# Expert bounds read two experts ahead inside the block loop, and attention maps formed negated with inverse sums on GpSimd

### What is the reference?

```python
# layer 0 attention, 8 heads of 64
s = einsum(q, k) * HEAD_DIM ** -0.5
p = softmax(s, axis=-1)
o = einsum(p, v)

# layer 1 attention, 8 heads with two maps each
s = einsum(q, k) * C_HEAD_DIM ** -0.5
p = softmax(s + bias, axis=-1)
a = p[:, :, 0] - lam * p[:, :, 1]
o = einsum(a, v)

# experts: tokens sorted by expert, every expert padded to whole blocks
y_block = (silu(x_block @ w1[e]) * (x_block @ w3[e])) @ w2[e]
```

### Which lines change?

Three things change. First, the block bounds: an expert's loop gets its two bounds ready-made, and the bound after them is read inside the block loop, ahead of the last of the eight groups of the first product, once for every block. At the start of a run of experts two bounds are read ahead. Second, the queries are scaled by the negated factor, and the line of relative-position biases is negated, so that the scores come out negated; the row minimum is then the bias of the exponential as it is, which is taken with scale -1, and the small VectorE operation that negated the maximum is gone. In layer 1 the exponential of each map now waits for its own map's minimum, where it waited for both. Third, the inverse of the row sums, and in layer 1 its product with lambda and the other sum, are done by GpSimd (as a power of -1) instead of VectorE, one column at a time.

```diff
@@ -102,7 +102,7 @@
         neghalf = keep.take("neghalf", [P, TT])
-        tabw = keep.take("tabw", [P, 1])
+        negone = keep.take("negone", [P, 1])
         iotaT = CT[:, C_COLS["ropec"][0]:C_COLS["ropec"][0] + T]
@@ -191,7 +191,6 @@
         sm = Region(small_at, 8 * KB)
-        mx = sm.take("mx", [P, 64])
         nmx = sm.take("nmx", [P, 64])
@@ -248,7 +247,7 @@
         s_side, s_sidecp, s_line_st = sem("s_side"), sem("s_sidecp"), sem("s_line_st")
-        s_lam = sem("s_lam")
+        s_lam, s_negone = sem("s_lam"), sem("s_negone")
         s_sq, s_rstd, s_hn, s_htps, s_hi, s_lo = (sem(n) for n in ("s_sq", "s_rstd", "s_hn", "s_htps", "s_hi", "s_lo"))
@@ -266,8 +265,8 @@
         s_s = [sem("s_s0"), sem("s_s1")]
-        s_mx = [sem("s_mx0"), sem("s_mx1")]
-        s_nmx = [sem("s_nmx0"), sem("s_nmx1")]
+        s_mx = [None, sem("s_mx1")]
+        s_nmx = [sem("s_nmx0")]
         s_exp = [sem("s_exp0"), sem("s_exp1")]
@@ -832,10 +831,10 @@
                     return pe.snap(pe.value_load(blkI[0:1, at], min_val=0, max_val=NBLK))
-                def expert(e, b0, i=0):
+                def expert(e, b0, b1, i=0, ahead=True):
                     static = isinstance(i, int)
-                    b1 = block_start(e + 1, i)
+                    b2 = None
                     def wait_piece(j):
@@ -855,6 +854,8 @@
                                                      WU[slot_of(e, q // 2)][:, k, q % 2 * HH:q % 2 * HH + HH], start=k == 0, stop=k == KD - 1)
+                                if ahead and k == KD - 2:
+                                    b2 = block_start(e + 2, i)
                         last.then_inc(s_g1[l], 1)
@@ -877,17 +878,18 @@
                         token_sums(3)
-                    return b1
+                    return b1, b2
                 pe.wait_ge(s_xcp[l], 3)
...
                 with pe.Fori(0, NE // UNROLL) as i:
-                    start = block_start(0, i)
+                    bounds = block_start(0, i), block_start(1, i)
                     for e in range(UNROLL):
-                        start = expert(e, start, i)
-                start = block_start(NE // UNROLL * UNROLL)
-                for e in range(NE // UNROLL * UNROLL, NE):
-                    start = expert(e, start)
+                        bounds = expert(e, *bounds, i, e < UNROLL - 1)
+                rest = NE // UNROLL * UNROLL
+                bounds = block_start(rest), block_start(rest + 1)
+                for e in range(rest, NE):
+                    bounds = expert(e, *bounds, 0, e < NE - 1)
                 tot = pe.snap(pe.value_load(blkI[0:1, NE:NE + 1], min_val=NE, max_val=NBLK))
@@ -967,7 +969,7 @@
                     act.wait_ge(s_side, j + 1)
-                    act.activation(line[:, j * 512:j * 512 + 512], B[6 + j][0:8, :], ACT.Copy).then_inc(s_sidecp, 1)
+                    act.activation(line[:, j * 512:j * 512 + 512], B[6 + j][0:8, :], ACT.Copy, scale=-1.0).then_inc(s_sidecp, 1)
                 act.wait_ge(s_lam, 2)
@@ -996,7 +998,7 @@
                     act.wait_ge(s_qktr, j + 2)
-                    act.activation(qT0[:, j, :], bank[:, :], ACT.Copy).then_inc(s_qT, 1)
+                    act.activation(qT0[:, j, :], bank[:, :], ACT.Copy, scale=-HD ** -0.5).then_inc(s_qT, 1)
                 for j in range(3):
@@ -1014,7 +1016,7 @@
                             i = 2 * n + o
-                            act.activation(P0[:, n % 2, o, :], B[4 + 2 * (n % 2) + o][:, :], ACT.Exp, scale=HD ** -0.5, bias=nmx[:, i:i + 1],
+                            act.activation(P0[:, n % 2, o, :], B[4 + 2 * (n % 2) + o][:, :], ACT.Exp, scale=-1.0, bias=nmx[:, i:i + 1],
                                            accum_out=ssum[:, i:i + 1]).then_inc(s_exp[0], 1)
@@ -1049,7 +1051,7 @@
                         def mid():
-                            evacuate(6, lambda a, b: act.activation(qT1[:, a, :], b[:, :], ACT.Copy, scale=HD ** -0.5))
+                            evacuate(6, lambda a, b: act.activation(qT1[:, a, :], b[:, :], ACT.Copy, scale=-HD ** -0.5))
                     elif G == 9:
@@ -1069,9 +1071,9 @@
                     if n < N:
-                        act.wait_ge(s_nmx[1], n + 1)
                         for m in range(2):
-                            act.activation(Pm[:, n % 2, m, :], Pm[:, n % 2, m, :], ACT.Exp, bias=nmx[:, 2 * n % 64 + m:2 * n % 64 + m + 1],
+                            act.wait_ge(s_mx[1], 2 * n + m + 1)
+                            act.activation(Pm[:, n % 2, m, :], Pm[:, n % 2, m, :], ACT.Exp, scale=-1.0, bias=nmx[:, 2 * n % 64 + m:2 * n % 64 + m + 1],
                                            accum_out=ssum[:, 2 * n + m:2 * n + m + 1]).then_inc(s_exp[1], 1)
@@ -1308,8 +1310,6 @@
                     for i in (2 * m, 2 * m + 1):
-                        dve.wait_ge(s_exp[0], i + 1)
-                        dve.reciprocal(rsum[:, i:i + 1], ssum[:, i:i + 1]).then_inc(s_rs[0], 1)
                         dve.wait_ge(s_rs[0], i + 1)
@@ -1319,9 +1319,7 @@
                     dve.wait_ge(s_s[0], n + 1)
-                    dve.tensor_reduce(mx[:, 2 * n:2 * n + 2], BB[:, 4 + 2 * (n % 2):6 + 2 * (n % 2), :], AX, ALU.max).then_inc(s_mx[0], 1)
-                    dve.wait_ge(s_mx[0], n + 1)
-                    dve.tensor_scalar(nmx[:, 2 * n:2 * n + 2], mx[:, 2 * n:2 * n + 2], -HD ** -0.5, None, ALU.mult).then_inc(s_nmx[0], 1)
+                    dve.tensor_reduce(nmx[:, 2 * n:2 * n + 2], BB[:, 4 + 2 * (n % 2):6 + 2 * (n % 2), :], AX, ALU.min).then_inc(s_nmx[0], 1)
                     if n >= 1:
@@ -1343,7 +1341,7 @@
                 splits(7)
-                splits(8, lambda: evacuate(7, lambda a, b: dve.tensor_scalar(qT1[:, 4 + a, :], b[:, :], HD ** -0.5, None, ALU.mult)))
+                splits(8, lambda: evacuate(7, lambda a, b: dve.tensor_scalar(qT1[:, 4 + a, :], b[:, :], -HD ** -0.5, None, ALU.mult)))
                 splits(9)
@@ -1352,11 +1350,6 @@
                     i = 2 * m
-                    dve.wait_ge(s_exp[1], 2 * m + 2)
-                    dve.reciprocal(rsum[:, i + 1:i + 2], ssum[:, i + 1:i + 2]).then_inc(s_rs[1], 1)
-                    dve.wait_ge(s_rs[1], m + 1)
-                    dve.tensor_scalar(rsum[:, i:i + 1], ssum[:, i:i + 1], rsum[:, i + 1:i + 2], lamt[:, 5:6], ALU.mult, ALU.mult
-                                      ).then_inc(s_ps2, 1)
                     dve.wait_ge(s_ps2, m + 1)
@@ -1403,10 +1396,8 @@
                         dve.tensor_tensor_reduce(out=Pm[:, n % 2, m, :], in0=B[2 * m + n % 2][:, :], in1=Wb[:, h % 2, o:stop:-1],
-                                                 scale=1.0, scalar=-3.0e38, op0=ALU.add, op1=ALU.max,
-                                                 accum_out=mx[:, 2 * n + m:2 * n + m + 1]).then_inc(s_mx[1], 1)
-                    dve.wait_ge(s_mx[1], 2 * n + 2)
-                    dve.tensor_scalar(nmx[:, 2 * n:2 * n + 2], mx[:, 2 * n:2 * n + 2], -1.0, None, ALU.mult).then_inc(s_nmx[1], 1)
+                                                 scale=1.0, scalar=3.0e38, op0=ALU.add, op1=ALU.min,
+                                                 accum_out=nmx[:, 2 * n + m:2 * n + m + 1]).then_inc(s_mx[1], 1)
                     if n >= 1:
@@ -1590,6 +1581,7 @@
             pool.memset(neghalf[:, :], -0.5).then_inc(s_tab, 1)
+            pool.memset(negone[:, :], -1.0).then_inc(s_negone, 1)
             def row_rstd(i):
@@ -1681,14 +1673,32 @@
                 selection(pool.snap(2 * pairs))
+            pool.wait_ge(s_negone, 1)
+            for i in range(A_HEADS * TT):
+                pool.wait_ge(s_exp[0], i + 1)
+                pool.tensor_tensor(rsum[:, i:i + 1], ssum[:, i:i + 1], negone[:, 0:1], ALU.pow).then_inc(s_rs[0], 1)
+
             experts(0)
...
             pool.wait_ge(s_tab, 2)
-            for h in range(C_HEADS):
+            pool.wait_ge(s_lam, 5)
+
+            def head_rstd(h):
                 cols = slice(TT * h, TT * h + TT)
...
                 pool.tensor_tensor(orstd[:, cols], ovar[:, cols], neghalf[:, :], ALU.pow).then_inc(s_pw, 1)
+
+            for m in range(C_HEADS * TT):
+                pool.wait_ge(s_exp[1], 2 * m + 2)
+                pool.tensor_tensor(rsum[:, 2 * m + 1:2 * m + 2], ssum[:, 2 * m + 1:2 * m + 2], negone[:, 0:1], ALU.pow).then_inc(s_rs[1], 1)
+                pool.wait_ge(s_rs[1], m + 1)
+                pool.tensor_scalar(rsum[:, 2 * m:2 * m + 1], ssum[:, 2 * m:2 * m + 1], rsum[:, 2 * m + 1:2 * m + 2], lamt[:, 5:6],
+                                   ALU.mult, ALU.mult).then_inc(s_ps2, 1)
+                if m >= 13 and m % TT == 1:
+                    head_rstd((m - 13) // TT)
+            for h in range(C_HEADS - 3, C_HEADS):
+                head_rstd(h)
             experts(1)
```

### Where does the old version spend its time?

The page is one execution under the profiler, slowest core; times in us unless marked ns, Lnnn a source line. Parts: engine busy times, 40 slices in busy tenths (PEclk is TensorE's granted clock), DMA queues, the critical chain, the costliest instruction groups (busy, mean ns, idle before and its releaser), DMA issues.

```text
span 1553.9 us, 40458 instructions
## 1 busy us (share of the span) xinstructions
PE 1303.0 (84%) x16222; PEld 856.0 (55%) x16223; DVE 929.4 (60%) x1890; ACT 543.7 (35%) x1026; POOL 354.5 (23%) x455
## 2 busy tenths in 40 slices
PE   7998995877777879897999899958989799978573
PEld 6875684544444545555888444855555455545342
DVE  5476735655555657777333798355777577756455
ACT  4517733322222223334322477322323233323122
POOL 4020002322222323332000001013333233323122
PEclk9999996999899989998999999978999999989897
DMA  4313047999999999995323110878599998999994
GB/s 173 110 57 143 2 190 289 411 427 428 427 426 431 426 428 427 418 427 201 114 83 108 51 37 12 325 271 350 217 409 429 427 400 352 426 429 426 428 427 170
DMA packets 60465, 455.65 MB, mean 293 GB/s; under 512 B 6341, under 2 KB 7937, under 8 KB 27057
## 3 DMA queue, kind: packets, MB, share of 16 engines
q1 hardware_dynamic: 53712, 439.01, 68.7%
q0 software_dynamic: 4896, 8.41, 1.5%
q10 hardware_dynamic: 1728, 6.29, 1.0%
HBM read 452.34 MB, written 6.32 MB: 295 GB/s over the span
## 4 chain that ended last, share of the span: by engine, by line
PE 68%; DMA 16%; issue 6%; DVE 5%; ACT 3%; SPq 1%; POOL 0%; DVEq 0%; POOLq 0%; ACTq 0%
PE bank L856 20%; PE bank L404 19%; DMA wu<-in_w 14%; PE bank L875 9%; PE bank L825 6%; DMA wd<-in_w 2%; PE bank L630 2%; PE bank L868 1%; PE bank L719 1%; PE bank L731 1%; ACT hT L1141 1%; PE bank L816 1%; PE bank L695 1%; PE bank L684 1%; PE bank L574 1%
## 5 line engine op out<-in xcount | busy, mean ns | idle before, releaser
L856 PE MATMUL bank<-wu,xT 128*32 128x256 f32 x6080 | 380.1, 406 | 127.6 <-issue 64.3
L1552 DVE TENSOR_TENSOR X<-bank,X 128x512 f32<-128x512 f32 x776 | 480.5, 681 | 5.8 <-PE bank L825 2.8
L856 PEld LDWEIGHTS bank<-wu,xT 128*32 128x32 f32 x6080 | 206.7, 117 | 273.8 <-issue 176.9
L1668 POOL TENSOR_SCALAR Sm<-CT,tgc 128x512 fp32r<-128x512 f32 x96 | 150.9, 1572 | 568.6 <-PE bank L825 568.6
L875 PE MATMUL bank<-wd,hT 128*32 128x256 f32 x3040 | 184.0, 381 | 20.2 <-ACT hT L1141 18.4
L1559 DVE TENSOR_TENSOR hh<-bank,sgate 64x256 f32<-64x256 f32 x95 | 40.5, 426 | 226.4 <-ACT sgate L1139 226.4
L369 DVE TENSOR_TENSOR wlo<-raw,whi 128x512 fp32r<-128x512 f32 (+1 forms) x112 | 76.2, 691 | 131.5 <-ACT whi L361 131.4
L875 PEld LDWEIGHTS bank<-wd,hT 128*32 128x32 f32 x3040 | 106.5, 109 | 70.0 <-issue 33.2
L1146 ACT ACTIVATE yhi<-bank,tgc 128x256 fp32r<-128x256 f32 x95 | 45.0, 473 | 272.8 <-PE bank L825 272.8
L1139 ACT ACTIVATE sgate<-bank 64x256 f32<-64x256 f32 x95 | 35.7, 376 | 295.3 <-PE bank L856 295.3
L1655 POOL DMA_INDIRECT xg<-hn_dram,icol x102 | 112.1, 1099 | 77.8 <-POOL icol L1652 77.8
(11 more groups left out here) (229 smaller groups left out, 1661.2 us busy)
## 6 DMA issues: line engine op xcount, KB each, us to landing
wu<-in_w SPq DMA_DIRECT2D x124, 2048.0 KB, 25.8
wd<-in_w SPq DMA_DIRECT2D x64, 2048.0 KB, 26.2
raw<-in_od_w_in SPq DMA_DIRECT2D x12, 1024.0 KB, 5.2
wu<-in_w SPq DMA_DIRECT2D x8, 1024.0 KB, 23.4
raw<-in_ev_w_in SPq DMA_DIRECT2D x6, 1024.0 KB, 5.1
raw<-in_ev_w_out SPq DMA_DIRECT2D x4, 1024.0 KB, 7.7
hn_dram<-HN ACTq DMA_DIRECT2D x8, 512.0 KB, 5.5
raw<-in_od_w_out SPq DMA_DIRECT2D x4, 1024.0 KB, 10.1
```

The lines of the kernel that those rows point to most:

```text
L856: last = pe.matmul(B[1][q * SLOT:q * SLOT + SLOT, 0:HH], xT[:, k, :], WU[slot_of(e, q // 2)][:, k, q % 2 * HH:q % 2 * HH + HH], start=k == ...
L1552: dve.tensor_tensor(xq, B[bank + q][:, :].rearrange("p (t c) -> p t c", t=2), xq, ALU.add).then_inc(signal, 1)
L1668: pool.tensor_scalar(Sm[:, :], iotaT, tgc[:, 0:1], None, ALU.is_equal).then_inc(s_sel1[l], 1)
```

### How fast was the old version?

| | |
|---|---|
| time, median of 3 runs | 1557.54 us (1553.48 to 1559.05) |
| profiled execution, own time | 1555.7 us |
| span of the profile | 1553.9 us |
| TensorE (PE) busy | 1303.0 us, 84% |
| VectorE (DVE) busy | 929.4 us, 60% |
| ScalarE (ACT) busy | 543.7 us, 35% |
| GpSimd (POOL) busy | 354.5 us, 23% |
| HBM over the span | 295 GB/s mean; up to 427 to 436 GB/s in the expert stages |
| chain that ended last | PE 68%, DMA 16%, issue 6%, DVE 5%, ACT 3% |

### What did the forecast say?

It took TensorE to all but set layer 1's attention, ScalarE's waits to hold layer 0's, and the weight stream to rule most expert time. Gains of 4, 2 and 1.5 us sum to 7.5 us, giving 1550 us, range 1541 to 1561.

### Did it help?

The kernel now needs 0.94% less time.

The changed kernel takes 1542.82 us (median of 4 runs, 1541.1 to 1543.24) against 1557.55 us: a ratio of 0.9906, with a 95% interval of 0.9892 to 0.992, so 14.7 us faster. The profiled execution's span is 1541.4 us, 12.5 us under the span before; the profiled execution before lay 1.8 us under its median.

What follows compares the result with a forecast made beforehand.

Steps and rivals of the forecast that it cites:

- Layer 1's attention: Layer 1's attention: TensorE busy 101 of 110 us nearly sets the pace; 19.1 us off VectorE wins only 4 us.
- GpSimd's slower answer: Layer 1's attention: GpSimd's power (1134 ns for four columns, reciprocal 155 ns) about paid for by an exponential one map earlier.
- Layer 0's attention: Layer 0's attention: ScalarE waits 10.9 us for the negated maximum; dropping 16 negations of about 169 ns, 2.7 us, counts 2.
- The bounds: Expert stages: six 0.65 us first-block gaps make 4 us; the in-loop read shows in part, so 1.5 us is won.
- the weight stream takes back most of it: Expert stages: the weight stream rules most of the time, and reads before an expert cost nothing there.
- The strongest way to a slower kernel: In-loop read stalls TensorE in each of 95 blocks, GpSimd's power comes late in both attentions: about 1566 us; slower, chance 0.17.

### Why was the prediction right in direction and half the size?

The prediction added 4 us for layer 1's attention, 2 us for layer 0's and 1.5 us for the expert blocks, 7.5 us in all, for 1550 us. Measured were 14.7 us, for 1542.8 us. The main cause is that two stages were held, for much of their length, by something that the change removes: layer 1's attention by VectorE's chain of small operations (7.8 us shorter), and the expert blocks of layer 1 by TensorE's read of a block bound ahead of each expert (4.0 us in the traces; 6.5 us for the whole kernel when the bounds were changed alone).

- Layer 1's attention was forecast at -4 us, since TensorE was busy 101 of 110 us and only its idle 9 us could be won, about half of them. It became 7.8 us shorter, 111.3 to 103.5 us. The step that failed is this averaging over the stage: once it had its first scores, VectorE went from one instruction to the next with no wait as long as 0.3 us. The first 15 of the 32 steps ran at 2.82 us, and only the later ones, which have the products with the values beside them, were near TensorE's pace. 6.3 us were won in those first 15. Taking the negation away alone made their step 2.63 us and the stage 106.2 us; moving the inverse sums and the lambda product to GpSimd alone gave 106.8 us; both gave 103.5 us. In the later steps each of these kernels settles at 11.7 us for every four steps, where the kernel before took 12.06 us; in the changed kernel VectorE's waits there end with TensorE's scores. So TensorE sets those steps, and the parts do not add up in full.
- That GpSimd's slower answer would be paid for by the first exponential starting one map earlier was right, and shown: GpSimd's power and product took 0.57 + 0.34 us against 0.16 + 0.27 us on VectorE, yet VectorE did not wait for them once. With the exponentials made to wait for both maps again, VectorE waited 0.55 us in every other one of the first 13 steps and the stage took 105.9 instead of 103.5 us.
- Layer 0's attention was forecast at -2 us, as ScalarE waited there for the negated maximum and 16 negations of 0.17 us would go; its two traces show 0.1 us (63.1 to 63.0 us). The negation did win time, about half of the term. Eight kernels were traced, with different parts of the change. From the fifth pair of score products to the last, the four that negate on VectorE took 37.1 us each and the four that do not took 36.0 us; every second step became 0.2 us shorter, the others did not. GpSimd's part won nothing here. What hid the 1.0 us in the profiled changed kernel is TensorE's clock, which that kernel's 3.4 us at 1.2 GHz reached later in the stage: 24 products and transposes took 3.48 us where they took 2.07 us before. With the same code for this stage and that stretch at 10.2 to 13.6 us, as in the kernel whose layer 1 exponentials wait for both maps, it took 61.6 us. Why the stretch comes where it comes, no run shows; how often it lies late in unprofiled runs is not known either.
- The bounds were forecast at -1.5 us, with six gaps of 0.65 us in one stretch and part of it given back by the read in the loop. The term was too small on both counts. The read in the loop shows nowhere: the 64 products around it take 3.59 to 3.66 us as before, and with the read two experts ahead but outside the loop the gap of 0.64 us returned and the kernel took 1558.3 us against 1558.0 us. And the gap stood ahead of some two thirds of the 64 experts, not of six: 41 of TensorE's 49 waits of this kind went, 28.9 us of them. That the weight stream takes back most of it was right: the lead in layer 1 grew by about 0.75 us at an expert's first block, to 16.9 us, of which 12.5 us were left after the last waits for weights, 3.6 us more than at the first block. In layer 0's blocks, where the stream ran at 415 GB/s on average, no gain shows (452.7 and 453.5 us). Layer 1's blocks took 479.0 to 479.7 us in the four traced kernels with the read in the loop, and 482.2 to 484.5 us in the four without.
- The strongest way to a slower kernel was that the read in the loop stalls each of 95 blocks and GpSimd's power comes late in both attentions, for 1566 us. By its own words the stalls alone would be 62 us (95 times 0.65 us), so 1566 us does not follow from it. The first did not happen. The second did only where the first exponential still waits for both maps: VectorE then waited 0.55 us in every other early step, and 0.35 us with GpSimd's part as the only change, and even so that kernel was 5.1 us faster.

The Trainium skill, Perfetto Trace Analysis, section "Sequencer Loop", says that a sequencer pushes an engine's instructions into a queue and carries out control instructions itself. The traces agree: the same read costs 0.64 us between an expert's last sums and the next expert's first product, and nothing between two groups of products. That the products already queued cover it is the likely reason; no trace shows the queue.

The projections of layer 1 became 1.5 us shorter (135.5 to 134.0 us), which the change did not aim at. 1.3 us of it lie in the 32 transposes that open the layer: they begin at 1.2 GHz, after TensorE has waited 5 us, and before the clock rose 5.6 us after the first of them, in the changed kernel 2.9 us after it. Open is why it rises sooner: of the eight traced kernels the three with the old loop have 25 or 26 of the 32 at the lower clock, the five with the new one 13 to 16, also the one whose read is outside the loop and which was no faster in all.

### What carries over to other kernels?

Before taking idle time of the busiest engine as the most that can be won, cut the stage into its steps and read the instructions of each engine without gaps: an engine that goes from one instruction to the next without a wait sets those steps, whatever its average share. Put a register read that a loop needs next inside the loop that runs now, ahead of work that does not depend on it, rather than between loops. Work moved to a slower engine wants its input earlier by about what it takes longer; look for a joint wait that can be split. Before a small term is called lost, compare the same products at the same granted clock.

### What was not expected of the hardware?

In layer 1's attention of the kernel before, 3.4 us ran at a granted clock of 0.5, the lower of TensorE's levels of 1.2 and 2.4 GHz, which makes 0.87 over a stretch of 13 us. In the kernel with the bounds changed alone the same stretch had 1.00. First the kernel before, then that kernel (us, PE, PEld, DVE, ACT, POOL busy, granted clock, DMA share, GB/s):

```profile
872.10:885.10 13.00, 9.92 (x42) 4.17 (x40) 11.93 (x41) 7.92 (x20) 0.00 (x0) 0.87 0.12 35
```

```profile
869.40:882.40 13.00, 8.48 (x42) 3.60 (x40) 11.96 (x40) 7.87 (x20) 0.00 (x0) 1.00 0.11 35
```

TensorE was busy 1.4 us longer for the same 42 products at the lower clock, and the stage took 111.3 and 111.4 us: where VectorE sets the step, the slower clock cost nothing, and it made TensorE look nearer its limit than it was. In layer 0's attention and at the start of layer 1's projections, where TensorE had no slack, a stretch at the lower clock cost 1.4 and 1.3 us.

GpSimd's power of one column took 566 ns in layer 1's attention and 617 ns in layer 0's, where the same operation on one column elsewhere in the kernel took 839 ns, and on four columns 1011 to 1183 ns.
